# Second attention: the place of the sums over values in TensorE's step

## The chip, the cores and the metric

The kernel runs on one core of a Trainium2 chip. Its time is the device time of one execution in microseconds (us), and the median of several runs counts. The engines of the core are called PE (TensorE, matmuls; PEld are its weight loads), DVE (VectorE), ACT (ScalarE), POOL (GpSimd) and SP (SyncE, which here issues transfers). Each engine works through its own list of instructions in order, and they wait for each other by semaphores.

## What is computed

The program is two transformer blocks on 512 tokens of width 1024. The change lies in the attention of the second block, which the kernel calls `nsa`. Cut to what matters:

```python
# 16 heads of 64, in 4 groups of 4 heads that share keys and values; slope s_h per head
s = q @ k_cmp.T - s_h * (t - centre)          # 31 compressed positions
o_cmp = softmax(where(visible, s, NEG)) @ v_cmp
s = q @ k_slc.T - s_h * distance              # selected blocks of 64: at 512 tokens all 8 are selected
o_slc = softmax(where(distance >= 0, s, NEG)) @ v_slc
s = q @ k_win.T - s_h * distance              # window of 512: all earlier tokens
o_win = softmax(where(distance >= 0, s, NEG)) @ v_win
o = gate0 * o_cmp + gate1 * o_slc + gate2 * o_win
```

So each head has two causal attentions over 512 tokens (b = 0 selected, b = 1 window) and one over 31 compressed positions.

## The kernel before

The program is a sequence of stages (`front`, `mla`, `peer`, `short`, `ffn`, `nsa_in`, `nsa`, `nsa_out`, `ffn`), each with its own lists for the engines. Only `nsa` (from line 2520) is touched.

**Units.** The causal scores of one head, b = 0 and 1, are four blocks of 128 queries each with 128, 256, 384 or 512 keys. `SEGMENTS` packs them into five units (i = 0 to 4) of 512 columns each, one PSUM bank: two units are one block of 512 keys, two are a block of 384 and one of 128, one is two of 256. For each group of four heads there are so 20 plain units and two more: "columns" (scores of the compressed positions for the four heads, 9 matmuls) and "rows" (the same, turned so that queries lie on partitions). They stand second and fourth in the group's 22 units. In all there are 88 units.

**What is done to a plain unit.**

- `score` (line 2602): matmuls of queries and keys into bank n % 3. Numbers are held as a high and a low part, so each product is two matmuls (`both`, lines 2590 and 2591).
- `reduce` on DVE (2778): adds the distance term and takes the least value of each row.
- exp on ACT (2705), `invert` on DVE (2802, the reciprocal of the row sums), a scaling on POOL (2750).
- `turn` (2634, its transposes at 2650): four transposes of 128x128 on PE, so that keys lie on partitions.
- high part on ACT (2720), then `low` on DVE (the low part, at 413 in a helper; it writes `nsa_pt_lo`).
- `add` (2653): the sum over values, again at 2590 and 2591, into the head's output bank. The unit i = 4 also has the sum over compressed values (`nsa_ptc`). "columns" and "rows" have no `add`.
- after a head's last `add`, ACT and DVE `flush` the head's output (2727, 2820).

**The order.** Every engine goes through steps s = 0, 1, 2, ... and in each step works on several units, each at another place of its chain. On PE, step s has `score(s)`, `turn(s - 6)` and `add(s - 8)` (`TL_` = 6, `PVL` = 8). On DVE, step s has, in this order, `reduce(s)`, `invert(s - 1)`, `low(s - 7)`, `flush(s - 10)`:

```python
                for s in range(n_units + PVL + 2):
                    if s < n_units:
                        reduce(s)
...
                    if 0 <= s - 1 < n_units:
                        invert(s - 1)
                    if 0 <= s - TL_ - 1 < n_units:
                        low(s - TL_ - 1)
                    if 0 <= s - PVL - 2 < n_units:
                        flush(s - PVL - 2)
```

`reduce(s)` waits for `score(s)` (semaphore `scored`); `add(n)` waits for `low(n)` (semaphore `pt_lo`, line 2658). `score(s)` itself waits only until the bank's unit three steps earlier is through its exp. For a columns unit DVE has no `reduce`, no `invert` and no `low`.

Of the kernel before, what the change touches and what calls it, by code (L numbers as in the profile page):

```python
# [2519 lines left out]
def nsa(kit, io):  # L2520
# [8 lines left out]
    with Stage(kit, "nsa") as st:  # L2529
# [32 lines left out]
        n_units = len(units)  # L2562
# [13 lines left out]
        TL_, PVL = 6, 8  # L2576

        def keys_of(j):
            return (j + 1) * P

        def source(h, b, j, i):

            for a, parts in enumerate(SEGMENTS):
                for b0, j0, col in parts:
                    if (b0, j0) == (b, j):
                        return (plain_to[place[(h, a)]] - 1) % PR, col + i * P

        def both(pe, out, w, x, start, stop):

            pe.matmul(out, w, x[0], start=start, stop=False)  # L2590
            return pe.matmul(out, w, x[1], start=False, stop=stop)

        with nc.Block() as block:

            @block.sync
            def _(sp):
                sp.dma_start(mask4[:, :], t["c_mask4"]).then_inc(mask_in, 16)

            @block.tensor
            def _(pe):  # L2600

                def score(n):
                    g, h, i = units[n]
                    bank = ps[:, n % SB, :]
                    if n >= SB:
                        m = n - SB
                        if units[m][2] == "columns":
                            pe.wait_ge(columns_out, units[m][0] + 1)
                        elif units[m][2] == "rows":
                            pe.wait_ge(subbed, units[m][0] + 1)  # L2610
                        else:
                            pe.wait_ge(exped, exps_to[m])
                    if i == "columns":
                        pe.matmul(bank, ident[:, :], vis[:, :], start=True, stop=False)
                        if g:
                            pe.wait_ge(emptied, 2 * g)
                        for a in range(HPG):
                            rows = (a + 1) * KC
                            last = KCP + (g + 1) * KC
                            x = q2[:, g * HPG + a, :]  # L2620
                            pe.matmul(bank[0:rows, :], kc_rows.hi[:, last - rows:last], x, start=False, stop=False)
                            mm = pe.matmul(bank[0:rows, :], kc_rows.lo[:, last - rows:last], x, start=False, stop=a == HPG - 1)
                    elif i == "rows":
                        pe.wait_ge(columns_out, g + 1)
                        for j in range(ST):
                            mm = pe.transpose(bank[:, j * P:(j + 1) * P], probs_c[:, j * P:(j + 1) * P], kit.ident[:, :])
                    else:
                        for b, j, col in SEGMENTS[i]:
                            n_keys = keys_of(j)
                            mm = both(pe, bank[:, col:col + n_keys], q2[:, h, j * P:(j + 1) * P],  # L2630
                                      k2.pair(slice(None), b, g, slice(0, n_keys)), True, True)
                    mm.then_inc(scored, 1)

                def turn(n):
                    g, h, i = units[n]
                    if i == "columns":
                        return
                    m = turns_to[n] - 1
                    bank = ps[:, SB + m % TB, :]
                    if m >= TB:  # L2640
                        pe.wait_ge(pt_lo, m - TB + 1)
                    if h is None:
                        pe.wait_ge(scaled, segs_to[n])
                        for j in range(ST):
                            mm = pe.transpose(bank[:, j * P:(j + 1) * P], probs_c[:, j * P:(j + 1) * P], kit.ident[:, :])
                    else:
                        pe.wait_ge(scaled, segs_to[place[(h, 2 if i < 2 else 4)]])
                        for e, (b, j, kb) in enumerate(TURNS[i]):
                            slot, col = source(h, b, j, kb)
                            mm = pe.transpose(bank[:, e * P:(e + 1) * P], probs[:, slot, col:col + P], kit.ident[:, :])  # L2650
                    mm.then_inc(turned, 1)

                def add(n):
                    g, h, i = units[n]
                    if h is None:
                        return
                    bank = ps[:, SB + TB + h % 2, :]
                    pe.wait_ge(pt_lo, turns_to[n])
                    if i == 0 and h >= 2:
                        pe.wait_ge(flushed, h - 1)  # L2660
                    if i == NK5 - 1:
                        if h == 0:
                            pe.wait_ge(vc_made, 2 * HPG)
                        both(pe, bank, vc2[:, h % HPG, g, :, :].rearrange("p c d -> p (c d)"), ptc.pair(slice(None)), False, False)
                    x = (plain_to[n] - 1) % XS
                    for b, kb, j, col in SUMS[i]:
                        width = SEQ - j * P
                        mm = both(pe, bank[:, j * P:], v2[:, kb, b * NG + g, :, :].rearrange("p c d -> p (c d)"),
                                  pt.pair(slice(None), x, slice(col, col + width)), i == 0, i == NK5 - 1 and kb == ST - 1)
                    mm.then_inc(summed, 1)  # L2670

                for s in range(n_units + PVL):
                    if s < n_units:
                        score(s)
                    if 0 <= s - TL_ < n_units:
                        turn(s - TL_)
                    if 0 <= s - PVL < n_units:
                        add(s - PVL)

            @block.scalar  # L2680
            def _(act):
# [384 lines left out]
```

## Time and profile before

| | us |
|---|---|
| median of 3 runs | 2910.97 (2910.94 to 2912.71) |
| the profiled execution, its own time | 2909.28 |
| its span, first to last instruction | 2907.5 |
| PE busy in the span | 2781.4 |
| DVE busy in the span | 1815.3 |
| ACT busy in the span | 1002.7 |
| POOL busy in the span | 1023.3 |

How to read it: the span is what the trace covers; the time of the execution is 1.78 us more. "Busy" is the time in which at least one instruction of the engine runs; PE's matmuls overlap, so two starts can lie nearer than one duration. An idle time stands in brackets behind the instruction that ended it, with the engine and line that released it. "Granted clock" is the share of TensorE's full 2.4 GHz.

### The profile page before, as it was taken

What the parts mean: (1) busy time and instruction counts of PE and PEld (TensorE: products, weight loads), DVE (VectorE), ACT (ScalarE), POOL (GpSimd) and SP (SyncE); (2) the same over time, 40 slices, a digit from 0 to 9 for tenths busy, and PEclk for the clock granted to TensorE, in tenths of its full rate; (3) what the DMA queues carried; (4) which work ended last, traced back from release to release, by engine and by line L of the source; (5) the groups of instructions that cost most, each with busy time, mean ns of one, the idle gap of its engine ahead of it and who ended that gap; (6) DMA issues with size and microseconds to landing.
All of it is one profiled execution on the core that took longest, in us unless ns stands there. A gap on an engine that the chain in (4) does not pass through costs nothing. (4 is left out here: it accounts for less than half of the span.)

```text
span 2907.5 us, 37970 instructions
## 1 busy us (share of the span) xinstructions
PE 2781.4 (96%) x14284; PEld 2449.3 (84%) x14284; DVE 1815.3 (62%) x3379; ACT 1002.7 (34%) x1572; POOL 1023.3 (35%) x649
## 2 busy tenths in 40 slices
PE   8798899999999999999999999999999798999998
PEld 7645799999999999999999787888878677788886
DVE  5767688989888587888887663323033888242301
ACT  4355233444434322222222323222233677322222
POOL 3413400211213242333331644444433354444442
PEclk9998999999999999999999999999999899999999
DMA  3102257787969998899896222333332100233332
GB/s 128 44 1 65 81 150 234 254 277 213 303 194 341 327 322 314 319 326 322 320 326 222 87 94 80 102 91 102 100 124 96 38 1 2 82 99 94 100 100 69
DMA packets 195638, 475.71 MB, mean 164 GB/s; under 512 B 17280, under 2 KB 103936, under 8 KB 193152
## 3 DMA queue, kind: packets, MB, share of 16 engines
q1 hardware_dynamic: 114000, 343.24, 36.2%
q0 software_dynamic: 27648, 100.68, 9.9%
q10 hardware_dynamic: 53808, 29.36, 3.3%
q8 instruction: 114, 1.87, 0.3%
q14 instruction: 68, 0.56, 0.1%
HBM read 415.45 MB, written 56.62 MB: 162 GB/s over the span
## 5 line engine op out<-in xcount | busy, mean ns | idle before, releaser
L271 ACT ACTIVATE w_hi<-w 128x1024 fp32r<-128x1024 f32 (+2 forms) x485 | 506.2, 1045 | 1236.4 <-DVE ffn_gates L2167 324.5
L281 POOL TENSOR_TENSOR w_lo<-w,w_hi 128x1024 fp32r<-128x1024 f32 (+2 forms) x229 | 541.6, 2377 | 719.2 <-ACT w_hi L271 719.2
L281 DVE TENSOR_TENSOR w_lo<-w,w_hi 128x1024 fp32r<-128x1024 f32 x256 | 313.5, 1225 | 149.7 <-ACT w_hi L271 115.3
L1446 POOL DMA_INDIRECT peer_gathered<-in_peer_u,peer_chosen_here x96 | 152.0, 1583 | 610.2 <-DVEq L1752 484.9
L316 PE MATMUL peer_psum<-xn_hi,w_hi 128*128 128x416 f32 x1024 | 364.7, 356 | 0.0
L316 PE MATMUL peer_psum<-peer_w_hi,w_hi 128*128 128x416 f32 x1024 | 359.7, 351 | 3.9 <-DVE peer_w_lo L413 3.1
L317 PE MATMUL peer_psum<-xn_lo,w_hi 128*128 128x416 f32 x1024 | 359.9, 351 | 0.0
L318 PE MATMUL peer_psum<-xn_hi,w_lo 128*128 128x416 f32 x1024 | 359.7, 351 | 0.0
L317 PE MATMUL peer_psum<-peer_w_lo,w_hi 128*128 128x416 f32 x1024 | 358.6, 350 | 0.0
L318 PE MATMUL peer_psum<-peer_w_hi,w_lo 128*128 128x416 f32 x1024 | 358.6, 350 | 0.0
L316 PE MATMUL ffn_psum<-ffn_hn_hi,w_hi 128*128 128x512 f32 x704 | 275.2, 391 | 9.4 <-DVE ffn_hn_lo L626 5.6
L317 PE MATMUL ffn_psum<-ffn_hn_lo,w_hi 128*128 128x512 f32 x704 | 274.7, 390 | 0.0
L318 PE MATMUL ffn_psum<-ffn_hn_hi,w_lo 128*128 128x512 f32 x704 | 274.5, 390 | 0.0
L1446 POOL DMA_INDIRECT peer_gathered<-in_peer_v,peer_chosen_here x96 | 165.2, 1721 | 285.9 <-DVEq L1911 272.6
L316 PEld LDWEIGHTS peer_psum<-peer_w_hi,w_hi 128*128 128x128 f32 x1024 | 192.3, 188 | 6.9 <-issue 4.8
L316 PEld LDWEIGHTS peer_psum<-xn_hi,w_hi 128*128 128x128 f32 x1024 | 193.0, 189 | 1.7
L317 PEld LDWEIGHTS peer_psum<-xn_lo,w_hi 128*128 128x128 f32 x1024 | 193.2, 189 | 1.1
L318 PEld LDWEIGHTS peer_psum<-xn_hi,w_lo 128*128 128x128 f32 x1024 | 192.8, 188 | 1.1
L318 PEld LDWEIGHTS peer_psum<-peer_w_hi,w_lo 128*128 128x128 f32 x1024 | 192.3, 188 | 0.9
L317 PEld LDWEIGHTS peer_psum<-peer_w_lo,w_hi 128*128 128x128 f32 x1024 | 192.3, 188 | 0.9
L1643 ACT ACTIVATE peer_act_out<-peer_psum 128x416 f32<-128x416 f32 x128 | 66.3, 518 | 354.3 <-PE peer_psum L318 308.0
L316 PEld LDWEIGHTS ffn_psum<-ffn_hn_hi,w_hi 128*128 128x128 f32 x704 | 132.5, 188 | 40.4 <-issue 6.4
(431 smaller groups left out, 5364.2 us busy)
## 6 DMA issues: line engine op xcount, KB each, us to landing
w<-in_peer_uT SPq DMA_DIRECT2D x128, 512.0 KB
w<-in_peer_v SPq DMA_DIRECT2D x128, 512.0 KB
w<-in_f_w_gu SPq DMA_DIRECT2D x88, 512.0 KB
peer_act<-peer_act_out SPq DMA_DIRECT2D x128, 208.0 KB
peer_gate<-peer_gates_out ACTq DMA_DIRECT2D x26, 1024.0 KB
peer_gates<-peer_gate SPq DMA_DIRECT2D x16, 1664.0 KB, 9.4
peer_act_in<-peer_act SPq DMA_DIRECT2D x128, 208.0 KB
w<-in_f_w_down SPq DMA_DIRECT2D x32, 512.0 KB
```

The lines of the kernel that those rows point to most:

```text
L271: act.activation(self.hi[:, x, 0:c], self.buf[:, x, 0:c], ACT.Copy).then_inc(self.rounded, 1)
L281: eng.tensor_tensor(self.lo[:, x, 0:c], self.buf[:, x, 0:c], self.hi[:, x, 0:c].bitcast(F32), ALU.subtract).then_inc(self.split, 1)
L316: pe.matmul(out, w[0], x[0], start=start, stop=False)
L317: pe.matmul(out, w[0], x[1], start=False, stop=False)
L318: return pe.matmul(out, w[1], x[0], start=False, stop=stop)
L1446: pool.indirect_dma_start(G[:, s % ROWS, :], None, table, bass.IndirectOffsetOnAxis(here[:, 0, at0:at0 + 1], 0))\
L1643: act.activation(Ao[:, c % AS, 0:DTOK], ps[:, c % 2, 0:DTOK], ACT.Gelu).then_inc(gelued, 1)
```

## The change

In PE's list of the stage `nsa` the call of `add` moves from the end of each step to its start. Its number does not change.

```diff
                 for s in range(n_units + PVL):
+                    if 0 <= s - PVL < n_units:
+                        add(s - PVL)
                     if s < n_units:
                         score(s)
                     if 0 <= s - TL_ < n_units:
                         turn(s - TL_)
-                    if 0 <= s - PVL < n_units:
-                        add(s - PVL)
```

PE has as many instructions as before; the lists of the other engines are the same to the last row.

The first place is on PE in the middle of the stage, at the sums of one head's units 3 and 4 (`nsa_pt` and `nsa_ptc` are the turned probabilities, `v_stacked` the values, `k_hi` and `nsa_k_lo` the keys). Before:

```order
L2590 MATMUL nsa_psum<-nsa_pt_hi,v_stacked 128x512
L2591 MATMUL nsa_psum<-nsa_pt_lo,v_stacked 128x512
L2590 MATMUL nsa_psum<-k_hi,q_stacked 128x256
L2591 MATMUL nsa_psum<-nsa_k_lo,q_stacked 128x256
L2590 MATMUL nsa_psum<-k_hi,q_stacked 128x256
L2591 MATMUL nsa_psum<-nsa_k_lo,q_stacked 128x256
L2650 MATMUL nsa_psum<-ident,nsa_probs 128x128 x4
L2590 MATMUL nsa_psum<-nsa_ptc_hi,nsa_vc_stacked 128x512
L2591 MATMUL nsa_psum<-nsa_ptc_lo,nsa_vc_stacked 128x512
```

The same sums in the changed kernel:

```order
L2590 MATMUL nsa_psum<-nsa_pt_hi,v_stacked 128x512
L2591 MATMUL nsa_psum<-nsa_pt_lo,v_stacked 128x512
L2590 MATMUL nsa_psum<-k_hi,q_stacked 128x384
L2591 MATMUL nsa_psum<-nsa_k_lo,q_stacked 128x384
L2590 MATMUL nsa_psum<-k_hi,q_stacked 128x128
L2591 MATMUL nsa_psum<-nsa_k_lo,q_stacked 128x128
L2650 MATMUL nsa_psum<-ident,nsa_probs 128x128 x4
L2590 MATMUL nsa_psum<-nsa_ptc_hi,nsa_vc_stacked 128x512
L2591 MATMUL nsa_psum<-nsa_ptc_lo,nsa_vc_stacked 128x512
```

Both lists go sum, score, turning, sum; but the score behind the sum of unit n is that of unit n + 9 before (two blocks of 256) and that of unit n + 8 now (384 and 128).

The second place is on PE in the changed kernel, some steps into a group, where the sum that would be due belongs to a unit that has none:

```order
L2650 MATMUL nsa_psum<-ident,nsa_probs 128x128 x4
L2590 MATMUL nsa_psum<-k_hi,q_stacked 128x512
L2591 MATMUL nsa_psum<-nsa_k_lo,q_stacked 128x512
L2650 MATMUL nsa_psum<-ident,nsa_probs 128x128 x4
L2590 MATMUL nsa_psum<-nsa_pt_hi,v_stacked 128x256
```

Here a turning, a score and the next turning follow each other with no sum between them. There are two such steps in each group, one for "columns" and one for "rows".

## Rows read from the trace of the kernel before

**Rows 1.** First line of the page.

```profile
span 2907.5 us, 37970 instructions
```

**Rows 2.** Windows of the stage: start:end, length, then busy us (count) of PE, PEld, DVE, ACT, POOL, granted clock, DMA share, GB/s.

```profile
2316.00:2460.00 144.00, 131.21 (x846) 114.28 (x847) 123.33 (x418) 117.29 (x345) 75.86 (x129) 0.98 0.01 1
...
2390.00:2400.00 10.00, 7.96 (x51) 6.97 (x52) 8.14 (x29) 7.09 (x24) 5.47 (x9) 1.00 0.00 1
```

**Rows 3.** Waits, 2299 to 2470: who waited for whom, us in total, times, longest.

```profile
PEld nsa_psum L2590 <- DVE nsa_pt_lo L413: 16.5, 29, 1.2
DVE nsa_psum L2778 <- PE nsa_psum L2591: 12.5, 25, 1.4
PE nsa_psum L2590 <- DVE nsa_pt_lo L413: 9.8, 20, 1.0
```

**Rows 4.** Timeline of DVE: start, duration, engine, line, instruction, [idle before <-releaser].

```profile
2371.49 0.68 DVE L2778 CUSTOM_DVE_ANT_0 nsa_psum<-nsa_psum,reach 128x512 f32<-128x512 f32 x1
...
2372.18 0.69 DVE L413 TENSOR_TENSOR nsa_pt_lo<-nsa_psum,nsa_pt_hi 128x512 fp32r<-128x512 f32 x1
...
2376.18 0.57 DVE L2778 CUSTOM_DVE_ANT_0 nsa_psum<-nsa_psum,reach 128x384 f32<-128x384 f32 x1 [0.26 <-PE nsa_psum L2591]
...
2376.99 0.67 DVE L413 TENSOR_TENSOR nsa_pt_lo<-nsa_psum,nsa_pt_hi 128x512 fp32r<-128x512 f32 x1
...
2379.36 0.69 DVE L2820 TENSOR_TENSOR attn2T<-nsa_psum,nsa_low_rows 64x512 f32<-64x512 f32 x1
```

**Rows 5.** Timeline of PE over one head, from one sum of its unit 2 to the next head's.

```profile
2371.01 0.39 PE L2590 MATMUL nsa_psum<-nsa_pt_hi,v_stacked 128*128 128x256 f32 x1
...
2372.92 0.50 PE L2590 MATMUL nsa_psum<-nsa_pt_hi,v_stacked 128*128 128x512 f32 x1 [0.18 <-DVE nsa_pt_lo L413]
...
2373.49 0.28 PE L2590 MATMUL nsa_psum<-k_hi,q_stacked 128*128 128x256 f32 x1
...
2373.85 0.28 PE L2591 MATMUL nsa_psum<-nsa_k_lo,q_stacked 128*128 128x256 f32 x1
...
2374.33 0.49 PE L2590 MATMUL nsa_psum<-nsa_ptc_hi,nsa_vc_stacked 128*128 128x512 f32 x1
...
2375.41 0.39 PE L2590 MATMUL nsa_psum<-k_hi,q_stacked 128*128 128x384 f32 x1
...
2379.38 0.38 PE L2590 MATMUL nsa_psum<-nsa_pt_hi,v_stacked 128*128 128x256 f32 x1
```

**Rows 6.** Timeline of PE and DVE at a group's units "columns" and "rows".

```profile
2379.96 0.40 PE L2614 MATMUL nsa_psum<-vis,ident_r 128*128 128x512 f32 x1
...
2381.82 0.39 PE L2622 MATMUL nsa_psum<-q_stacked,kc_lo 128*128 128x512 f32 x1
...
2384.94 0.62 PE L2626 MATMUL nsa_psum<-ident,nsa_probs_c 128*128 128x128 f32 x4
...
2387.00 0.67 DVE L413 TENSOR_TENSOR nsa_pt_lo<-nsa_psum,nsa_pt_hi 128x512 fp32r<-128x512 f32 x1
...
2388.31 0.68 DVE L2791 TENSOR_REDUCE nsa_small<-nsa_probs_c 128x16 f32<-128x512 f32 x1
...
2389.41 0.68 DVE L413 TENSOR_TENSOR nsa_pt_lo<-nsa_psum,nsa_pt_hi 128x512 fp32r<-128x512 f32 x1
```

**Rows 7.** Timeline of PE: first sum with the score behind it, and first sum without scores.

```profile
2315.92 0.80 PE L2590 MATMUL nsa_psum<-nsa_pt_hi,v_stacked 128*128 128x512 f32 x1 [0.50 <-DVE nsa_pt_lo L413]
...
2317.58 0.41 PE L2591 MATMUL nsa_psum<-nsa_k_lo,q_stacked 128*128 128x256 f32 x1
...
2459.15 0.38 PE L2590 MATMUL nsa_psum<-nsa_pt_hi,v_stacked 128*128 128x256 f32 x1 [0.42 <-DVE nsa_pt_lo L413]
```

**Rows 8.** Windows and timeline of PE: the granted clock around idle times of PE.

```profile
2310.00:2320.00 10.00, 7.89 (x30) 7.10 (x31) 7.69 (x30) 5.64 (x19) 5.15 (x9) 0.52 0.01 2
...
2311.62 1.12 PE L2650 MATMUL nsa_psum<-ident,nsa_probs 128*128 128x128 f32 x4 [3.48 <-POOL nsa_probs L2750]
...
2392.83 0.63 PE L2650 MATMUL nsa_psum<-ident,nsa_probs 128*128 128x128 f32 x4 [1.48 <-POOL nsa_probs L2750]
```

## Prediction

> **What bounds the kernel now.** I read the span first: 2907.5 us [rows 1], in an execution of 2909.28. The change touches one stage, so I went on to the windows of that stage [rows 2]: in 144 us from 2316 to 2460 PE is busy 131.2 and DVE 123.3. The reader is to see two engines near their limit at once: neither alone is the bound, and what one does while the other works decides. Then the waits [rows 3]: PE's sums wait for DVE's low parts (16.5 + 9.8 = 26.3 us, at the weight load or at the matmul), and DVE's reductions wait for PE's scores (12.5 us). Both are small against 144, because in each step the engines work side by side. Last I read the timeline of both over one head [rows 4, 5]: from 2371.01 to 2379.38 a head's five steps take 8.37 us, 1.67 a step.
>
> **Who waits for whom in a step.** DVE's list has `reduce(s)`, `invert(s - 1)`, `low(s - 7)`. So the low part of unit s - 8 is made in DVE's step s - 1, behind `reduce(s - 1)`, which needs `score(s - 1)`.
>
> Before, `add(s - 8)` stands behind `score(s)`. When PE stops there for DVE's step s - 1, the scores for DVE's step s are already made, so DVE goes on without a pause while PE sums. Now `add(s - 8)` stands ahead of `score(s)`. PE stops for the end of DVE's step s - 1 with that score unmade, and DVE, once done, has nothing to reduce until PE has summed and scored. Each engine waits out the other's turn. Only the turning, which follows the score, still runs beside DVE. The rotation moves each sum one step nearer to its low part, and two steps of distance were exactly what the overlap needed.
>
> So a step becomes: sum, then score (PE), then reduce, invert and low (DVE), with a hand-over each way. It goes on from step 8, the first sum, to step 87, the last score.
>
> **The terms.** All are in us.
>
> - Sums: 0.57 from the first matmul to the score behind it (2372.92 to 2373.49); with the compressed part 1.08 (2374.33 to 2375.41) [rows 5]. One unit in five has that part: mean 0.67. Steps 8 to 87 hold 72 sums (80 units less eight without one): 48.2.
> - Scores: 0.64, 2373.49 to the end of the last matmul, 2373.85 + 0.28 [rows 5]; every plain unit has the same 512 columns. There are 74 plain scores, but in eight steps no sum is due, and there the score goes ahead beside DVE's work: 66 x 0.64 = 42.2.
> - DVE: from the reduction's start to the low part's end 1.38 for one block (2371.49 to 2372.87) and 1.48 for two (2376.18 to 2377.66) [rows 4]. Two units of five are of the first kind: mean 1.44, 74 x 1.44 = 106.6.
> - Columns units: nine matmuls, 2379.96 to 2382.21 [rows 6], and the turning behind them, 0.36 (2373.85 to 2374.33 less the 0.12 between score matmuls, 2373.49 to 2373.85 in three gaps [rows 5]), because DVE has no reduction in that step that could cover it: 3 x 2.61 = 7.8.
> - Rows units: transposes to low part 2.73 (2384.94 to 2387.67), and 1.10 for the longer inversion a step later (2388.31 to 2389.41), less 0.1 for the usual reciprocal [rows 6]: 3 x 3.73 = 11.2.
> - Hand-overs: a low part ends at 2372.87 [rows 4] and the sum starts at 2372.92 [rows 5], 0.05. Each way 69 times: 138 x 0.05 = 6.9.
> - The first two such steps run at half clock, as now: sum and score there take 2.07 (2315.92 to 2317.99 [rows 7]) where the same two take 1.21 (2372.92 to 2374.13 [rows 5]). 2 x 0.86 = 1.7.
>
> The sum is 224.6. The same stretch takes 2459.15 - 2315.92 = 143.2 now [rows 7], which already holds its own waits of both kinds. So +81.4. In the last eight steps there are no scores; each turning goes behind a sum of mean 0.67 instead of ahead of it, which costs between nothing and 8 x 0.67 = 5.4. I take 1.5, nearer to nothing, because two more turnings are already under way there. In all +82.9.
>
> **What stays hidden.** The flush on DVE (0.69 [rows 4]) follows the low part and lies beside PE's 1.31 of sum and score. The turning lies beside DVE's 1.44. ACT and POOL get longer steps for the same work. No transfer or queue of SP is passed, and the stages behind `nsa` only start later. The 26.3 us of PE's waits [rows 3] don't come back: they grow to some 70.
>
> **The clock.** Granted clock is 1.00 over 2390 to 2400, with PE busy 7.96 of 10 us [rows 2] and an idle time of 1.48 in it; it was at half over most of 2310 to 2320, behind an idle time of 3.48 [rows 8]. In the new step PE would idle about 1.44 + 0.1 - 0.36, some 1.2, in 2.9. That is shorter than the gap that the clock stood, but it comes in every step, so full clock is what I take, not what is shown. The Trainium skill speaks against it: "TensorE: Matmul & The Clock Gate", section "A second HAM failure mode: psum-queue depth-cycling", tells of frequent short idle times between groups of matmuls that make the clock swing between its two levels. By the rule part of the steps would run at half clock; by the row of 2390 to 2400 none would. No run here shows that pattern.
>
> **Bounds.** Low: hand-overs free (-6.9), all DVE steps 1.38 (-4.4), no tail (-1.5): +70, 2979. High: DVE steps 1.48 (+3.0), hand-overs twice as long (+6.9), the whole tail (+3.9): +97, 3006. Forecast: 2909.28 + 82.9 = 2992. That is against the profiled execution, which is 1.7 us (0.06%) under the median of the runs, less than the 0.2% (about 6 us) that a measurement of this kernel can tell from no change.
>
> **Rivals.**
>
> 1. *The clock swings* (chance 0.18). The mechanism is the one above: idle time in every step. At half clock a sum and a score take 0.86 more; over all 72 sums that is +62, 3054; over half of them +31, 3023. It decides where the granted clock in the stage falls clearly under 1.00 away from its start. For it: a trace in which PE rests for two fifths of each step hasn't been seen. Against: the clock held over 1.48.
> 2. *The rotation changes nothing* (0.02). The loop's calls only change places in a circle, and eight steps lie between score and sum. Then 2911. Against: DVE's order, in which the low part of unit s - 8 comes behind `reduce(s - 1)`; at 2372.92 the sum is released 0.05 behind that low part even now [rows 4, 5], so there is no spare step. That the change does not do what it says is excluded by PE's list, which is as written.
> 3. *Faster: the waits of the sums vanish* (0.03). Place: PE at `add`, for `nsa_pt_lo`. If DVE's step s - 1 were over by the time that PE has turned and comes to step s, the sum would run at once, and up to 26.3 us would go: 2883. It decides at the point where DVE's 1.44 falls under PE's turning of 0.36 behind the same score. Against: it is four times as long.
>
> **How the numbers follow.** The serial step has 0.77, all of it between 2979 and 3006 by the bounds. Rival 1 has 0.18, 2 has 0.02, 3 has 0.03. The range is 2976 to 3035: all of the first, and most of the first rival up to some two thirds of the steps at half clock. Slower by over 0.2%: 0.95; within: 0.02; faster: 0.03.
>
> **What would show it.** In the new profile the stretch from the first sum to the last score, 143 now, is near 225, and a head's five steps some 14 instead of 8.37. DVE's reductions wait for PE's scores about 69 times, over 80 us in total instead of 12.5; PE's sums wait for low parts some 70 us instead of 26.3. The durations of single instructions stay, and the granted clock from 2330 on is 1.00. ACT's high parts cause DVE no more waits. I am wrong if DVE shows no wait for scores of about 1.3 in each plain step, if PE's waits sink, or if the time moved lies in another stage.

## Result and the profile after

The changed kernel takes 3013.67 us (median of 4 runs, 3006.16 to 3017.64); the kernel before, on the same chip, 2911.41 (4 runs). The ratio is 1.0348, with a 95% interval from 1.0335 to 1.0361: slower by 102 us, where +82.9 was forecast. The profiled execution took 3013.04. Its first lines:

```profile
span 3011.2 us, 37970 instructions
...
PE 2820.2 (94%) x14284; PEld 2476.1 (82%) x14284; DVE 1816.9 (60%) x3379; ACT 1004.0 (33%) x1572; POOL 1021.3 (34%) x649
```

The instructions are as many as before [rows 1]; the span is 103.7 longer. Nearly all of that lies between the start of the first sum and the start of the last score's last matmul: 2315.9 to 2456.9 before (141.0), 2317.2 to 2559.3 now (242.1). That is +101.1; the start of the stage gives 1.3 and its tail (last score to last sum, 11.0 before, 12.1 now) another 1.1. The first of these distances, from first sum to last score, is "the stretch" below and is used for all runs; the forecast for it is 141.0 + 81.4 = 222.4.

The windows of the stage in the changed kernel; columns as in [rows 2]:

```profile
2317.00:2562.00 245.00, 167.51 (x850) 135.91 (x851) 125.10 (x420) 119.08 (x346) 75.79 (x130) 0.84 0.00 1
2330.00:2365.00 35.00, 23.34 (x137) 18.71 (x137) 17.72 (x61) 17.25 (x50) 10.73 (x20) 1.00 0.00 1
2372.00:2394.00 22.00, 17.98 (x61) 14.88 (x62) 9.87 (x34) 8.23 (x25) 6.42 (x11) 0.50 0.00 0
2440.00:2462.00 22.00, 17.65 (x60) 14.71 (x61) 9.94 (x36) 8.23 (x25) 6.11 (x10) 0.50 0.00 1
2509.00:2531.00 22.00, 18.36 (x64) 15.17 (x64) 9.79 (x35) 8.23 (x27) 6.41 (x11) 0.51 0.00 1
...
2370.00:2371.00 1.00, 0.43 (x4) 0.14 (x2) 1.00 (x5) 0.11 (x1) 0.00 (x0) 0.60 0.00 0
2371.00:2372.00 1.00, 0.00 (x0) 0.00 (x0) 0.93 (x4) 1.00 (x5) 0.02 (x1) 0.50 0.00 0
...
2394.00:2395.00 1.00, 0.56 (x5) 0.32 (x3) 0.92 (x4) 0.96 (x4) 0.54 (x2) 0.95 0.00 0
```

The first row answers to [rows 2]. DVE does the same work (125 us against 123) in a stage 100 us longer, and is now busy for half of it. PE's 131 us have become 167 for the same matmuls, for the greater part because the mean granted clock is 0.84 instead of 0.98. The rest is there at full clock too: the second row has 23.34 us for 137 matmuls, 0.170 each, where [rows 2] has 0.155 over 144 us. The next four rows show how that mean is made: 1.00 over 35 us, and three stretches of 22 us at 0.50, the lower level (1.2 GHz). The Trainium skill's "TensorE: Matmul & The Clock Gate", section "A second HAM failure mode: psum-queue depth-cycling", which the prediction weighed and set aside, says that frequent short idle times make the clock swing; these rows agree with it.

The waits of the stage, 2299 to 2590:

```profile
DVE nsa_psum L2778 <- PE nsa_psum L2591: 115.3, 75, 3.6
ACT nsa_probs L2705 <- DVE nsa_small L2778: 115.2, 69, 3.3
PEld nsa_psum L2590 <- DVE nsa_pt_lo L413: 102.9, 75, 3.1
PE nsa_psum L2590 <- DVE nsa_pt_lo L413: 81.1, 74, 2.3
...
DVE nsa_pt_lo L413 <- ACT nsa_pt_hi L2720: 4.3, 10, 1.0
```

Against [rows 3], DVE's wait for PE's scores has grown from 12.5 to 115.3, and PE's wait for low parts (matmul row) from 9.8 to 81.1, 74 times instead of 20. (The rows of PEld and of PE show the same pauses from two sides and can't be added.) Each engine now waits for the other once in nearly every step.

The timeline of DVE and PE: first sums and one whole step at full clock, then sums up to and inside the first half-clock stretch.

```profile
2329.95 0.50 PE L2590 MATMUL nsa_psum<-nsa_pt_hi,v_stacked 128*128 128x512 f32 x1 [1.02 <-DVE nsa_pt_lo L413]
...
2332.77 0.50 PE L2590 MATMUL nsa_psum<-nsa_ptc_hi,nsa_vc_stacked 128*128 128x512 f32 x1 [1.11 <-DVE nsa_pt_lo L413]
...
2336.13 0.50 PE L2590 MATMUL nsa_psum<-nsa_pt_hi,v_stacked 128*128 128x512 f32 x1 [1.13 <-DVE nsa_pt_lo L413]
...
2343.65 0.67 DVE L413 TENSOR_TENSOR nsa_pt_lo<-nsa_psum,nsa_pt_hi 128x512 fp32r<-128x512 f32 x1
...
2344.38 0.50 PE L2590 MATMUL nsa_psum<-nsa_pt_hi,v_stacked 128*128 128x512 f32 x1 [1.02 <-DVE nsa_pt_lo L413]
...
2344.95 0.33 PE L2590 MATMUL nsa_psum<-k_hi,q_stacked 128*128 128x384 f32 x1
...
2345.36 0.28 PE L2591 MATMUL nsa_psum<-nsa_k_lo,q_stacked 128*128 128x128 f32 x1
2345.47 0.62 PE L2650 MATMUL nsa_psum<-ident,nsa_probs 128*128 128x128 f32 x4
...
2345.67 0.57 DVE L2778 CUSTOM_DVE_ANT_0 nsa_psum<-nsa_psum,reach 128x384 f32<-128x384 f32 x1 [1.35 <-PE nsa_psum L2591]
...
2346.48 0.67 DVE L413 TENSOR_TENSOR nsa_pt_lo<-nsa_psum,nsa_pt_hi 128x512 fp32r<-128x512 f32 x1
...
2347.21 0.50 PE L2590 MATMUL nsa_psum<-nsa_ptc_hi,nsa_vc_stacked 128*128 128x512 f32 x1 [1.11 <-DVE nsa_pt_lo L413]
...
2348.30 0.33 PE L2590 MATMUL nsa_psum<-k_hi,q_stacked 128*128 128x256 f32 x1
...
2348.71 0.29 PE L2591 MATMUL nsa_psum<-nsa_k_lo,q_stacked 128*128 128x256 f32 x1
...
2350.57 0.50 PE L2590 MATMUL nsa_psum<-nsa_pt_hi,v_stacked 128*128 128x512 f32 x1 [1.14 <-DVE nsa_pt_lo L413]
...
2365.29 0.50 PE L2590 MATMUL nsa_psum<-nsa_pt_hi,v_stacked 128*128 128x512 f32 x1 [1.05 <-DVE nsa_pt_lo L413]
...
2368.63 0.44 PE L2590 MATMUL nsa_psum<-nsa_pt_hi,v_stacked 128*128 128x384 f32 x1 [1.73 <-DVE nsa_pt_lo L413]
...
2372.55 0.58 PE L2590 MATMUL nsa_psum<-nsa_pt_hi,v_stacked 128*128 128x256 f32 x1 [2.12 <-DVE nsa_pt_lo L413]
...
2376.30 0.80 PE L2590 MATMUL nsa_psum<-nsa_pt_hi,v_stacked 128*128 128x512 f32 x1 [0.70 <-DVE nsa_pt_lo L413]
...
2379.84 0.80 PE L2590 MATMUL nsa_psum<-nsa_ptc_hi,nsa_vc_stacked 128*128 128x512 f32 x1 [0.60 <-DVE nsa_pt_lo L413]
...
2384.43 0.79 PE L2590 MATMUL nsa_psum<-nsa_pt_hi,v_stacked 128*128 128x512 f32 x1 [1.46 <-DVE nsa_pt_lo L413]
```

DVE's low part ends at 2344.32, PE's sum starts at 2344.38, its score at 2344.95 and ends at 2345.64. DVE's reduction starts at 2345.67, its low part ends at 2347.15, and the next sum starts at 2347.21. Of PE's work only the turning (2345.47) runs beside DVE's. That step takes 2.83 us and the next (to 2350.57) 3.36. Two steps with sums of the same sizes at half clock take 3.54 (2376.30 to 2379.84) and 4.59. Their scores are others, one block of 512 columns, so the price of half clock can't be read from them exactly; a later run has the very same steps at both levels.

### The profile page after: what moved, and what is told of

The parts are those of the page before. It is cut to its first block and busy times, and to the rows that moved or that the text cites. A ratio compares the mean times of both kernels' runs of the same rounds, so it can differ in the third digit from the quotient of the medians.

```text
span 3011.2 us, 37970 instructions
## 1 busy us (share of the span) xinstructions
PE 2820.2 (94%) x14284; PEld 2476.1 (82%) x14284; DVE 1816.9 (60%) x3379; ACT 1004.0 (33%) x1572; POOL 1021.3 (34%) x649
```

## Experiments

All ratios are to runs of the kernel before on the same chip. Two things had to be told apart: the serial step (the forecast) and the clock (rival 1).

**The distance.** Two kernels change the place of the sum and its distance in opposite ways. The first keeps the sums first and gives back one step of distance:

```diff
-                for s in range(n_units + PVL):
-                    if 0 <= s - PVL < n_units:
-                        add(s - PVL)
+                for s in range(n_units + PVL + 1):
+                    if 0 <= s - PVL - 1 < n_units:
+                        add(s - PVL - 1)
```

> Sums first in the step as in the change, but of one unit earlier (unit s - 9 in step s). Theory (the low part that a sum needs must lie a DVE step further back, so that the next score is made meanwhile): in the steady part this is the order of before, so 2911, within 0.2%, DVE's waits for scores near 12 us in the stage and the clock full. Rival (a sum at the start of the step is bad by its place): as slow as the change, 3000 or more.

Measured: 2914.49 us (10 runs), ratio 1.0001 [0.9984, 1.0018]. The second keeps the order of before and takes a step away:

```diff
-                    if 0 <= s - PVL < n_units:
-                        add(s - PVL)
+                    if 0 <= s - PVL + 1 < n_units:
+                        add(s - PVL + 1)
```

> Sums last in the step as before, but of one unit later (unit s - 7 in step s). Theory: the same serial turn of PE and DVE as in the change, 3000 to 3018, with DVE waiting over 100 us for scores. Rival (the place in the step counts): 2911.

Measured: 3009.74 us (4 runs), ratio 1.0338 [1.0307, 1.0368]. The two are less than they seem: PE's list in the first is, instruction by instruction, that of the kernel before, and in the second that of the changed kernel. So they show what the change is, a sum moved one step nearer to its low part, and they repeat both kernels; they don't show yet why a step costs so much. The second has a further use: the same list as the changed kernel, profiled once more, with the clock at half elsewhere. Two windows of it, and three of its sums:

```profile
2317.00:2557.00 240.00, 159.50 (x848) 129.14 (x849) 125.34 (x417) 118.52 (x346) 75.52 (x129) 0.89 0.00 1
2330.00:2344.00 14.00, 11.89 (x41) 9.80 (x41) 4.44 (x18) 5.45 (x17) 2.94 (x5) 0.50 0.00 1
...
2329.68 0.80 PE L2590 MATMUL nsa_psum<-nsa_pt_hi,v_stacked 128*128 128x512 f32 x1 [0.82 <-DVE nsa_pt_lo L413]
...
2333.44 0.80 PE L2590 MATMUL nsa_psum<-nsa_ptc_hi,nsa_vc_stacked 128*128 128x512 f32 x1 [0.70 <-DVE nsa_pt_lo L413]
...
2338.15 0.80 PE L2590 MATMUL nsa_psum<-nsa_pt_hi,v_stacked 128*128 128x512 f32 x1 [0.72 <-DVE nsa_pt_lo L413]
```

These are the steps that the changed kernel goes through at full clock from 2329.95 on, with the same sums and the same scores. Here they take 3.76 and 4.71 instead of 2.82 and 3.36: half clock costs 0.94 in the plain step and 1.35 in that with the compressed part.

**Which neighbour matters.** First the sum is moved past the turning alone; then the score is put last, so that the sum stands ahead of it but behind the turning:

```diff
                         score(s)
-                    if 0 <= s - TL_ < n_units:
-                        turn(s - TL_)
                     if 0 <= s - PVL < n_units:
                         add(s - PVL)
+                    if 0 <= s - TL_ < n_units:
+                        turn(s - TL_)
```

> One part of the change alone: the sum moves ahead of the turning but stays behind the score. Theory (only the score counts): DVE has its next score while PE sums, so 2905 to 2925, with no serial step; a few us may go since the turning, and with it the next high part, comes later. Rival (being ahead of the turning costs too): 2940 or more.

Measured: 2918.75 us (10 runs), ratio 1.0027 [1.0011, 1.0043]. Its waits, 2299 to 2470:

```profile
PEld nsa_psum L2590 <- DVE nsa_pt_lo L413: 33.1, 49, 1.6
...
DVE nsa_psum L2778 <- PE nsa_psum L2591: 18.9, 31, 2.2
PE nsa_psum L2590 <- DVE nsa_pt_lo L413: 18.1, 35, 1.4
```

PE meets the unfinished low part more often (18.1 instead of 9.8), but DVE waits only 6 us more (18.9 instead of 12.5): the next score is made, so the pause of PE stays PE's own. The price is small, some 8 us by the ratio. The second edit, against the changed kernel, puts the turning ahead of the sum:

```diff
                 for s in range(n_units + PVL):
+                    if 0 <= s - TL_ < n_units:
+                        turn(s - TL_)
                     if 0 <= s - PVL < n_units:
                         add(s - PVL)
                     if s < n_units:
                         score(s)
-                    if 0 <= s - TL_ < n_units:
-                        turn(s - TL_)
```

> The other part of the change alone: the sum moves ahead of the score but stays behind the turning (turn, sum, score). Theory (the sum ahead of the score makes the step serial): 2990 to 3020, as the change, with DVE waiting about 100 us for scores. Rival (both moves are needed): under 2960.

Measured: 3017.23 us (4 runs), ratio 1.037 [1.0343, 1.0396]. Its row of DVE's waits in the stage:

```profile
DVE nsa_psum L2778 <- PE nsa_psum L2591: 114.4, 70, 3.6
```

It is the changed kernel's row again (115.3). This order takes the turning ahead of the score too, so by itself it doesn't single out the sum. The pair that does is the run before it and the changed kernel: both have the sum ahead of the turning and the turning behind the score, and only in the changed kernel the sum is ahead of the score. Nearly the whole price, 1.0348 against 1.0027, belongs to that crossing.

**Is the step serial?** In a serial step, work of DVE that stands behind the low part runs while PE sums and scores, and is free; work ahead of it delays the sum and is paid in full. In a step that overlaps, neither is true. The same useless reduction (result not read by anything) was put behind the low part in the changed kernel, ahead of it, and behind it in the kernel before:

```diff
+        spare = st.sb("spare", [P, 128])
...
                         pt.write_lo(dve, (slice(None), (plain_to[n] - 1) % XS), src).then_inc(pt_lo, 1)
+                    if h is not None:
+                        dve.tensor_reduce(spare[:, plain_to[n]:plain_to[n] + 1], reach[:, :], AX, ALU.min)
```

> The change, with one reduction of 512 columns more on DVE (about 0.7 us) behind each plain low part, on data that nobody reads. Theory (behind the low part DVE only waits for PE's sum and score, some 1.35): the added work is hidden, 3005 to 3025. Rival (DVE's busy time sets the pace): 80 x 0.6 = 48 more, 3060.

Measured: 3012.73 us (4 runs), ratio 1.0355 [1.0328, 1.0381], the changed kernel's time. Groups of DVE by line in the stage (busy, mean ns, idle ahead of them; one line is added above, so L2778 is L2779 here):

```profile
L2779 DVE CUSTOM_DVE_ANT_0 nsa_psum<-nsa_psum,reach 128x512 f32<-128x512 f32 (+3 forms) x128 | 61.6, 510 | 66.2 <-PE nsa_psum L2592 65.4
L2816 DVE TENSOR_REDUCE nsa_spare<-reach 128x1 f32<-128x512 f32 x80 | 54.1, 676 | 0.0
```

Most of the 54.1 us of new work came out of DVE's wait for scores: 115.3 in the changed kernel, 65.4 here. The clock of this profile happened to be higher (0.91 over the stretch instead of 0.84, in the table below), which fits a stretch that is even 7 us shorter. Ahead of the low part:

```diff
                     src = ps[:, SB + (turns_to[n] - 1) % TB, :]
+                    if h is not None:
+                        dve.tensor_reduce(spare[:, plain_to[n]:plain_to[n] + 1], reach[:, :], AX, ALU.min)
```

> The same added reduction ahead of each plain low part instead. Theory (all of DVE's work from the score to the low part is on the serial path): 74 x 0.6 to 0.7, 44 to 52 more than the change, 3055 to 3075, while the same work behind the low part costs nothing. Rival: the same as behind.

Measured: 3067.26 us (4 runs), ratio 1.0528 [1.0493, 1.0563], 53.6 above the changed kernel. The same groups:

```profile
L2779 DVE CUSTOM_DVE_ANT_0 nsa_psum<-nsa_psum,reach 128x512 f32<-128x512 f32 (+3 forms) x128 | 61.6, 511 | 117.4 <-PE nsa_psum L2592 117.3
...
L2812 DVE TENSOR_REDUCE nsa_spare<-reach 128x1 f32<-128x512 f32 x80 | 53.7, 671 | 3.2 <-ACT nsa_pt_hi L2721 3.1
```

And its stretch, as a window:

```profile
2322.40:2608.60 286.20, 173.44 (x838) 139.61 (x839) 165.11 (x483) 117.60 (x341) 73.88 (x126) 0.81 0.00 1
```

53.7 us of work, 53.6 us of time, and DVE waits as long as without it. That the two agree so closely is luck: the mean clock of the stretch is 0.81 here and 0.84 in the changed kernel, which by the rate worked out below is some 7 of the 53.6. The work itself is paid nearly in full, not to the last microsecond. In the kernel before, behind the low part (the edit of the first):

> The kernel before, with the same reduction more on DVE behind each plain low part as in the run that put it into the change. Theory (before, PE and DVE work side by side, DVE busy 123 of 144 us, so that added work on DVE soon sets the pace): 20 to 48 more, 2930 to 2960, where the change took it for nothing. Rival (there is slack for it in either order): 2911 to 2917.

Measured: 2936.44 us (4 runs), ratio 1.0085 [1.0055, 1.0116]: about 22 us where in the changed kernel it was free. A window of its stage:

```profile
2314.00:2480.00 166.00, 138.86 (x839) 116.30 (x839) 159.60 (x485) 116.58 (x341) 74.33 (x127) 0.97 0.00 1
```

DVE, busy 159.6 of 166 us, sets the pace there. The kernel before overlaps, the changed one does not.

**The clock.** PE's pauses are filled with matmuls whose result the next score overwrites; they wait for the same bank as that score, so they can run in the pause:

```diff
+                def fill(n):
+                    g, h, i = units[n]
+                    if n < PVL or i in ("columns", "rows"):
+                        return
...
+                    for k in range(4):
+                        pe.matmul(ps[:, n % SB, :], q2[:, h, 0:P], k2.hi[:, 0, g, :], start=True, stop=True)
...
                 for s in range(n_units + PVL):
+                    if s < n_units:
+                        fill(s)
                     if 0 <= s - PVL < n_units:
```

> The change, with four matmuls of 512 columns more in each plain step from step 8 on, ahead of the sum and written to the score's bank, where the score overwrites them. They use PE's idle time and compute nothing. Theory (about 82 us of the loss are the serial step, about 20 are half clock in three stretches): granted clock 1.00 in the stage from its first warm step on, 2990 to 2998, in spite of over 60 added matmul groups. Rival (the half clock is a by-product and the serial step alone makes 102 us): no gain, 3013, or more by up to 15 for the added matmuls.

Measured: 3001.42 us (4 runs), ratio 1.0304 [1.0275, 1.0334], with the clock at 1.00 but above the expected time. The filling had been put into all 74 plain steps from step 8 on, also those without a sum, where PE has no pause. So it was left out of 11 steps:

```diff
-                    if n < PVL or i in ("columns", "rows"):
+                    if n < PVL or units[n - PVL][1] is None or units[n - 1][2] == "columns" or i in ("columns", "rows"):
```

> The change with four matmuls more per step again, now only in steps in which PE really waits (not where no sum is due, nor behind columns), so that they should hide altogether. Theory: granted clock 1.00 in the warm part, the stretch from first sum to last score 222 to 226 us as forecast for full clock, 2988 to 2997. Rival (the step itself is longer than forecast, whatever the clock): stretch over 230, 3000 or more.

Measured: 2997.8 us (4 runs), ratio 1.0285 [1.0258, 1.0311], 83 us above the kernel before (2914.31 there). Its window and waits (the sum's line is L2590 still, the reduction's L2794):

```profile
2330.00:2540.00 210.00, 183.44 (x1011) 142.42 (x1009) 115.33 (x382) 107.94 (x313) 67.77 (x116) 1.00 0.00 1
```

```profile
DVE nsa_psum L2794 <- PE nsa_psum L2591: 96.3, 69, 3.6
...
PE nsa_psum L2590 <- DVE nsa_pt_lo L413: 29.4, 55, 1.2
```

Full clock over 210 us, and PE still waits in 55 steps: the filling lies in the pause. DVE's wait stays, 96.3. The stretch is 226.4. With half the filling (two matmuls instead of four):

> The same with two matmuls instead of four. Theory: if two are enough to keep the clock full, as with four, 2988 to 2997; if not, stretches at half clock come back and the time lies between that and the 3013 of the change. In either case the time follows the granted clock of the stage: about 0.2 us for each us at half clock.

Measured: 3001.12 us (4 runs), ratio 1.0301 [1.0269, 1.0333]; the stretch is 226.4, as with four. The ratios of the two can't be told apart; that the stretch doesn't move when the filling is halved says that the filling itself costs nothing. Both medians lie a little above the 2988 to 2997 expected.

The stretch and its mean granted clock in five profiles with the serial step give the price of half clock:

| kernel | stretch, us | mean clock |
|---|---|---|
| changed kernel | 242.1 | 0.84 |
| turning, sum, score | 240.9 | 0.88 |
| sum last, seven steps | 237.5 | 0.89 |
| reduction behind the low part | 234.8 | 0.91 |
| filled, four matmuls | 226.4 | 0.99 |

The lower the clock, the longer the stretch. At two levels of 1.00 and 0.50 a mean of 0.84 over 242.1 is 2 x 0.16 x 242.1 = 77 us at half, and 0.99 is 5; the 15.7 us between those rows are 0.22 us for each us at half. The two steps seen at both levels give 0.27: (0.94 + 1.35) lost in 3.76 + 4.71.

**One step more.** If distance is what overlap needs, the order of before with nine steps should do better than with eight:

```diff
-        TL_, PVL = 6, 8
+        TL_, PVL = 6, 9
```

> The order of before with one step more between score and sum (PVL = 9 instead of 8 on all engines). Theory (each step of distance removes waits until none are left): PE's waits of 26 us for low parts mostly go, so 2885 to 2908, faster than both kernels. Rival (before, both engines are so near their limits that the waits only move elsewhere, to the scores or to the four slots for the turned parts): 2911 within 0.3%.

Measured: 2896.36 us (6 runs), ratio 0.9945 [0.9926, 0.9965]: faster than both kernels. Its window, and its waits in the stage:

```profile
2316.00:2448.00 132.00, 124.63 (x834) 112.03 (x832) 119.62 (x414) 115.42 (x343) 74.53 (x129) 0.98 0.01 1
```

```profile
PEld nsa_psum L2650 <- DVE nsa_pt_lo L413: 11.2, 12, 2.2
...
DVE nsa_psum L2778 <- PE nsa_psum L2591: 7.6, 11, 1.7
```

The wait of a sum's matmul for a low part has fallen from 9.8 [rows 3] to 0.2 us, too little for these rows. What PE still waits for is a turning's bank (L2650), which DVE's low part frees. PE is busy 124.6 of 132 us: here the stage is near its bound.

## Why the prediction was right, and where it was not

**Who waits for whom: right.** The prediction read from DVE's list that a low part for unit s - 8 comes behind `reduce(s - 1)`, and so that the sum ahead of `score(s)` makes the engines take turns. The crossing runs show that the place of the sum against the score decides (+0.27% past the turning alone, +3.48% past the score too), and the reductions show the turns themselves: 54 us of DVE work free on one side of the low part, paid nearly in full on the other. The hidden flush is work of the first kind; the hidden turning is seen at 2345.47. One sentence went too far: two steps of distance were not "exactly what the overlap needed", since a third takes another 13.5 us off.

**The terms: right, with 4 us missing.** At full clock the stretch is 226.4 instead of 222.4. In the step shown, the sum takes 0.57 and DVE 1.48 as put in, the hand-overs 0.06 and 0.03 instead of 0.05. The score takes 0.69 (2344.95 to 2345.64) instead of 0.64. The term took the score of one place for all, but a score depends on its blocks and on the sum ahead of it: two blocks of 256 columns, 0.64 in the prediction's row, take 0.70 (2348.30 to 2349.00) behind a sum that ends in a block of 128. A head's five steps (2341.71 to 2356.19) take 14.48, where the terms give 5 x (0.67 + 0.64 + 1.44 + 0.10) = 14.25; over 14.4 heads that is 3.3 of the 4. The tail gave 1.1 instead of 1.5, and the start of the stage, which had no term, 1.3. With the pauses filled the whole change costs 83 us by the medians, where the sum gave 82.9; that the two agree to the last digit is chance, since the interval of that ratio is 15 us wide.

**The clock: the step that failed.** "In the new step PE would idle ... some 1.2, in 2.9. That is shorter than the gap that the clock stood, but it comes in every step, so full clock is what I take". The pause of a plain step was as said (1.02 to 1.14; at a group's "rows" unit and a step later it was 1.73 and 2.12, which the prediction did not weigh for the clock), and full clock was not: 0.84, where the prediction named "the granted clock from 2330 on is 1.00" as its mark. The inference was from one gap of 1.48 in [rows 2, 8] to a pattern that repeats, with PE resting two fifths of each step. Filling the pauses takes the clock back to 1.00 and the ratio from 1.0348 to 1.0285, some 18 us; between the profiles the stretch differs by 15.7. So rival 1 came true in part: its mark was seen, and its price of 0.86 a step is near the 0.94 measured on a plain one. About a third of the stretch ran at half clock, where that rival spoke of half the steps (3023) or all (3054). The result lies between it and the forecast, inside the range because the range had been drawn to include two thirds of such steps; the forecast itself held only for full clock. Seen from here, its chance of 0.18 was low.

**The waits: right in kind, too small.** DVE's 115.3 (75 times) stand against "about 69 times, over 80"; the sums' 81.1 at the matmul against "some 70". The 26.3 that the prediction set beside its 70 adds the weight load's wait to the matmul's, which are one pause seen twice (at 2347.82 in the kernel before, 0.60 and 0.36 ahead of the same sum); 9.8 is the number to compare. ACT's high parts cause less waiting, 4.3 in total instead of 8.1, as said.

**Rivals 2 and 3: fallen.** The rotation is no mere circle (PE's list differs, by one step for each sum), and no wait went. One step more of distance does what rival 3 hoped for from the change: the waits of the sums all but vanish, and 13.5 us with them by the medians (2909.88 to 2896.36). The 26.3 that it put at most is too much for the same reason as above.

## What to carry to other kernels

In a pipelined loop over units, moving one call past another is a change of distance by one step: list, for each consumer, the producer's own list up to that product, and ask whether the producer needs something in that list which the waiting engine has yet to make. If so, expect the two engines to take turns and the step to become the sum of both, as here. When PE begins to pause in every step, read the granted clock as a cost of its own, and give the case a fair chance even if a single pause of that length did no harm before.

## What the runs showed of the hardware

- **The clock swung while PE paused for one to two microseconds in each step, and not at fixed places.** In the changed kernel PE paused 1.05 and 1.73 (the rows at 2365 and 2368). Then the clock fell at about 2370.2, as the mean of 0.60 over 2370 to 2371 says, while PE was still turning: the pause of 2.12 that ends at 2372.55 began only at 2370.43. The two further stretches at half began alike, behind pauses of 1.05 and 1.73 and 0.4 us ahead of a longer one. The clock came back to 0.95 over 2394 to 2395, after PE had worked from 2389.91 on without a pause. But the kernel with seven steps, whose list on PE is the same, stood at 0.50 over 2330 to 2344, where the changed kernel had 1.00, and at 1.00 over 2370 to 2380, with pauses of 1.05 and 1.73 ending at 2369.22 and 2372.55. So neither the list nor those pauses fix the places. What does is not settled. Whether the spread of the changed kernel's runs (3006 to 3018) comes from it is not settled either: the mean clock of the whole run is 0.975 in the fastest and 0.971 in the slowest, but also 0.971 in that of 3013.04.
- **Useless matmuls paid.** 252 matmuls of 512 columns that compute nothing made the changed kernel faster by 16 us between the medians (3013.67 to 2997.8), 18 by the ratios: they lie in pauses, and the clock over 2330 to 2540 is 1.00.
- **The price of work depends on its side of a hand-over.** The same 54 us of DVE work cost nothing, about 22 or nearly 50 us, by where it stood and in which kernel.
